# Every second weight load of the late FFN issued from ScalarE's queue instead of SyncE's

## The chip, the cores and the metric

The kernel runs on the 8 cores of one Trainium2 chip. Every core runs the same program on its own rows and its own copy of all weights; the cores exchange nothing. The time is the device time of the slowest core in microseconds (us).

## The reference

One step of a one-layer encoder on 512 prompt frames and 8 streams of 16 frames, in fp32, with width D = 2048. What matters here is its last part, the FFN of width 5632, whose three weight matrices are 2048x5632, 2048x5632 and 5632x2048:

```
hf = rmsnorm(x, p['g_pre_ffn'])
ff = (jax.nn.silu(hf @ p['w_gate']) * (hf @ p['w_up'])) @ p['w_down']
x = x + rmsnorm(ff, p['g_post_ffn'])
```

Before it stand the input projection, the two token mixers (mLSTM and S5) and the output projection `w_out`. The change doesn't touch them.

## The kernel before

**Work of a core.** Each core owns 64 prompt rows and the 16 rows of one stream: 80 rows (`TO`). In the FFN those 80 rows are the stationary operand and the weights stream through TensorE, so a core must read every weight of the FFN from HBM once.

**Units.** The weights come in units. Units 0 to 51 belong to the projections and `w_out`, units 52 (`U_FFN`) to 191 to the FFN: for each block b of the hidden width 16 units of `w_gate`, 16 of `w_up`, then 16 (or 12) of `w_down`. A unit is 128 rows of a matrix by 2048 columns (1024 KB). Block 2 is narrower, so its gate and up units, 148 to 179, have 1536 columns (768 KB). The units by stage are: gate 52 to 67, up 68 to 83, down 84 to 99; gate 100 to 115, up 116 to 131, down 132 to 147; gate 148 to 163, up 164 to 179, down 180 to 191.

**Path of a unit.** A DMA brings it into one of 13 buffers `raw`. ScalarE rounds it to fp32r in two halves (`hi`, L1164), VectorE subtracts that from the original in two halves (`lo`, L1569, in place of `raw`), and TensorE multiplies hi by hi, hi by lo and lo by hi of the rows (`wide_unit`, L658): 12 matmuls of 512 columns for a unit of 2048 columns, 9 for a narrow one. TensorE counts finished units in the semaphore `unit_done`. A wait for the value n is over when units 0 to n - 1 are done. There are three `hi` buffers: `hi(n + 2)` is made in ScalarE's turn n, which begins when unit n - 1 is done, while TensorE works on unit n.

**Order of the loads.** `RAW3_SLOT` gives each unit from 32 on its buffer and `RAW3_BEFORE` the unit that held it before. In the late FFN that is the unit 13 earlier: unit 77 takes the buffer of 64, unit 191 that of 178. SyncE (SP) issues all units in their order, each after the wait of L568:

```
                elif n >= U_GLU:
                    sp.wait_ge(unit_done, RAW3_BEFORE[n] + 1)
                sp.dma_start(as_unit(raw_of(n)[:, 0:512 * banks_of(n)], k), src).then_inc(raw_loaded(n), 16)
```

**Between up and down.** After the last up unit VectorE multiplies the hidden banks (`hidden_bank`, L2032), TensorE turns them (L1113), ScalarE and VectorE split them (L1526, L2037), and only then the down units begin. VectorE's program has `lo` of the first down unit ahead of `hidden_bank`. ScalarE's own queue issues seven small DMAs in the whole kernel before, none of them in the FFN.

Of the kernel before, what the change touches and what calls it, by code (L numbers as in the profile page):

```python
# [53 lines left out]
U_GLU, U_OUT, U_FFN = 32, 36, 52  # L54
# [74 lines left out]
N_UNITS = U_FFN  # L129
# [12 lines left out]
RAW3_SLOT, RAW3_BEFORE = {}, {}  # L142
_ring = [(_slot, None) for _slot in range(RAW3 - len(RAW3_JOIN))]
for _n in range(U_GLU, N_UNITS):
    RAW3_SLOT[_n], RAW3_BEFORE[_n] = (RAW3_JOIN[_n], None) if _n in RAW3_JOIN else _ring.pop(0)
    _ring.append((RAW3_SLOT[_n], _n))


def banks_of(n):

    stage, b, k = FFN_UNIT.get(n, (None, 0, 0))
    return BLOCK_BANKS[b] if stage in ("gate", "up") else 4
# [21 lines left out]
def build(nc, a, o):  # L174
# [59 lines left out]
    def raw_of(n):  # L234
        return (raw1 if n < U_GLU else raw3)[raw_slot(n)]
# [119 lines left out]
    with ExitStack() as ctx:  # L355
# [91 lines left out]
        def unit_source(n):  # L447

            if n < U_S5:
                return rows_of(w_in, 4 * P * (n - U_K), QK // 2), 4  # L450
            if n < U_V:
                c, j = divmod(n - U_S5, 4)
                return rows_of(w_in, 4 * P * j, COL_U + 512 * c), 4
            if n < U_GLU:
                kind, i = VO_ORDER[n - U_V]
                c, j = divmod(i, 4)
                return rows_of(w_in, 4 * P * j, {"v": COL_V, "o": COL_OG, "q": 0}[kind] + 512 * c), 4
            if n < U_OUT:
                c, j = divmod(n - U_GLU, 2)
                return rows_of(w_glu, 4 * P * j, 512 * c), 4  # L460
            if n < U_FFN:
                k = OUT_TILES[n - U_OUT]
                return w_out[P * k:P * (k + 1), :].unsqueeze(1), 1
            stage, b, k = FFN_UNIT[n]
            if stage == "down":
                row = UNIT * b + P * k
                return w_down[row:row + P, :].unsqueeze(1), 1
            cols = slice(UNIT * b, UNIT * b + 512 * BLOCK_BANKS[b])
            return (w_gate if stage == "gate" else w_up)[P * k:P * (k + 1), cols].unsqueeze(1), 1

        def as_unit(t, k):
            return t.rearrange("p (k n) -> p k n", k=k)

        def raw_loaded(n):
            return (raw1_loaded if n < U_GLU else raw3_loaded)[raw_slot(n)]
# [66 lines left out]
        @block.sync  # L542
        def _(sp):
            def load(n):

                src, k = unit_source(n)
                if RAW1 <= n < U_GLU:
                    sp.wait_ge(unit_done, n - RAW1 + 1)
                elif U_GLU <= n < U_GLU + len(RAW3_AFTER):

                    sp.wait_ge(unit_done, RAW3_AFTER[n - U_GLU])
                    if n == U_GLU + len(RAW3_AFTER) - 1:

                        sp.wait_ge(y_done, BLOCKS)
                        sp.wait_ge(c0_turned, 1)
                elif n in RAW3_JOIN and n < U_FFN:

                    sp.wait_ge(ob_ready, 2)
                    sp.wait_ge(unit_done, U_OUT)
                elif n in RAW3_JOIN:  # L560

                    sp.wait_ge(cp_done, 2)
                    sp.wait_ge(cs_done, 1)
                    if n == U_FFN + 20:
                        sp.wait_ge(rows_stored, 32)
                        sp.wait_ge(out_stored, 16 * OUT_SMALL)
# [4 lines that stand above are left out]
            def small(dst, src):  # L571
                sp.dma_start(dst, src).then_inc(small_loaded, 16)  # L572

            def rows(t):
                sp.dma_start(xrow[t][0:ROWS[t], :], x_rows[P * t:P * t + ROWS[t], :]).then_inc(rows_loaded[t], 16)  # L575

            rows(0)
            load(0)
            rows(1)
            load(1)  # L580
            for t in range(2, TT):
                rows(t)
            load(2)
            small(rows_in[R_CONV:R_CONV + CONV, :], a["w_conv"][0])
            for r, name in ((R_BCONV, "b_conv"), (R_BGLU, "b_glu"), (R_GMH, "g_mh"), (R_S5D, "s5_d")):
                small(rows_in[r:r + 1, :], a[name])
            small(rows_in[R_HIST:NROWS, :], a["state_conv"][0, 0])
            for r, name in ((4, "s5_lam_re"), (5, "s5_lam_im")):
                small(dis[:, r, :], a[name][0].rearrange("(a g) p -> a (g p)", g=2))
            small(ldt[:, 0, :], a["s5_log_dt"][0].rearrange("(a g) -> a g", g=2))  # L590
            for r in range(2):
                small(b_in[:, r, :, :], s5_b[r][0].rearrange("(a g) p i -> (g p) a i", g=2))
                small(cn[:, r, :, :], s5_c[r][0].rearrange("(k q) i p -> (q i) k p", q=8))
                small(s5_io[:, r, :], s5_state[r][0, 0].rearrange("(a g) p -> a (g p)", g=2))
            small(bgate[0:4, :], a["b_igate"].rearrange("o h -> h o"))
            small(bgate[32:36, :], a["b_fgate"].rearrange("o h -> h o"))
            small(m0s[:], a["state_mlstm_m"][0].rearrange("b h -> h b"))
            small(n_in[:], a["state_mlstm_n"][0, 0])
            small(gate_w[:], cols_of(w_in, COL_GATE, 8))
            for n in range(RAW1, U_S5 + 6):  # L600
                load(n)


            sp.wait_ge(lam_ready, 1)
            sp.wait_ge(silu_done, H)
            sp.wait_ge(gates_stored, 32)
            for g in range(2):
                sp.dma_start((r_li, r_lf)[g][:], gate_dram[g]).then_inc(gates_loaded, 16)
            sp.dma_start(r_pad[:], a["pad_rows"]).then_inc(gates_loaded, 16)
            for n in range(U_S5 + 6, U_FFN + 12):  # L610
                load(n)
            sp.wait_ge(mix_normed, 4)
            sp.dma_start(g_post[:], a["g_post_ffn"].broadcast_to((TO, D))).then_inc(g_last_loaded, 16)
            for n in range(U_FFN + 12, N_UNITS):
                load(n)
            for c in range(4):
                if c < 3:
                    sp.wait_ge(y_ready, c + 1)
                else:
                    sp.wait_ge(y_last_ready, 1)  # L620
                sp.dma_start(o["y_own"][:, 512 * c:512 * (c + 1)], xres[:, 512 * c:512 * (c + 1)]
                             ).then_inc(rows_stored, 16)
            sp.wait_ge(out_stored, 16 * OUT_SMALL)
            sp.wait_ge(rows_stored, 16 * (2 + 4))
# [519 lines left out]
        def _(act):  # L1144
# [376 lines left out]
            for stage, b in FFN_ORDER:  # L1521
                banks = 4 * b
                if stage == "turn":
                    for c in range(BLOCK_BANKS[b]):
                        act.wait_ge(h_turned, banks + c + 1)
                        act.activation(h_hi[:, 4 * c:4 * c + 4, :],  # L1526
                                       psum[:, 4 + c, 0:4 * TO].rearrange("p (k n) -> p k n", k=4),
                                       ACT.Copy).then_inc(h_hi_ready, 1)
                    continue
                if stage == "up":  # L1530
                    first = FFN_FIRST["gate", b]
                    for c in range(BLOCK_BANKS[b]):
                        if c < BLOCK_BANKS[b] - 1:
                            act.wait_ge(banks_done, BANKS_DONE["gate", b] + c + 1)
                        else:
                            act.wait_ge(unit_done, first + KT)
                        if b:
                            act.wait_ge(h_turned, banks - 4 + c + 1)
                        act.activation(hid[:, 512 * c:512 * (c + 1)], psum[0:TO, 4 + c, :],  # L1539
                                       ACT.Silu).then_inc(sg_ready, 1)  # L1540
                for n in range(FFN_FIRST[stage, b], FFN_FIRST[stage, b] + (KT if stage != "down" else 4 * BLOCK_BANKS[b])):
                    act.wait_ge(unit_done, n)
                    if n + 2 < N_UNITS:
                        hi(n + 2)
                    if n == FFN_FIRST["down", NFB - 1]:

                        act.activation(stat[0:TO, 0, 4:5], ones[0:TO, :], ACT.Sqrt)
# [742 lines left out]
```

## Time and profile before

| | us |
|---|---|
| median of 3 runs (963.54 to 967.12) | 964.53 |
| the profiled execution | 961.75 |
| span of its slowest core (core 1) | 960.0 |
| spans of the eight cores | 944.0 to 960.0 |
| first FFN matmul of core 1 | about 558 |
| last FFN matmul of core 1 | about 948 |

The profile is that of core 1. In its section 2 the span is cut into 40 slices of 24 us. The FFN fills the slices from the 24th on. In the rows "PE" is TensorE's matmuls, "SPq" and "ACTq" are the instruction queues of SyncE and ScalarE, in which DMAs are issued, and q1, q10 and q0 are the DMA queues that SyncE, ScalarE and GpSimd fill.

### The profile page before, as it was taken

The page shows a single profiled execution, that of the slowest core. Times are in us where ns is not written, and L with a number is a line of the kernel's source. Part 1 is how long each engine was busy: PE and PEld are TensorE (multiplying, and loading weights), DVE is VectorE, ACT ScalarE, POOL GpSimd, SP SyncE. Part 2 cuts the span into 40 slices and gives each one's busy share as a digit, 9 for nine tenths or more (in the row PEclk, how much of TensorE's full clock was granted, in tenths as well). Part 3 has the DMA queues.
Part 4 walks back from the last instruction along what each step waited for, and adds up shares of the span by engine and source line. Part 5 has one row for each costly group of instructions (what it writes and reads, how often), then busy time and mean ns, then how long its engine had stood idle before and what let it go on. Part 6 is the DMA issues. An engine that isn't in the chain of part 4 may idle for free.

```text
span 960.0 us, 11633 instructions; the slowest of 8 cores (944.0 to 960.0 us)
## 1 busy us (share of the span) xinstructions
PE 867.6 (90%) x4512; PEld 621.8 (65%) x4512; DVE 654.1 (68%) x857; ACT 506.2 (53%) x666; POOL 242.9 (25%) x447
## 2 busy tenths in 40 slices
PE   1499999999989898888899999999999989999895
PEld 1377899889766675656556766566666656655463
DVE  1562577366326977548676698789888888878775
ACT  1542424243223352422775657876777766667663
POOL 0000494218974979881000100000000000000001
PEclk9899999999999998989999889999999999999988
DMA  9974227642152334875999989999999999999991
GB/s 142 180 83 135 45 44 69 65 59 75 44 88 89 88 118 124 133 113 150 329 344 305 341 272 338 342 345 331 339 343 344 322 346 344 328 335 340 335 363 44
DMA packets 56545, 205.80 MB, mean 214 GB/s; under 512 B 16041, under 2 KB 16245, under 8 KB 39642
## 3 DMA queue, kind: packets, MB, share of 16 engines
q1 hardware_dynamic: 55246, 199.84, 72.7%
q0 software_dynamic: 1056, 4.13, 1.6%
q10 hardware_dynamic: 188, 1.09, 0.3%
q8 instruction: 35, 0.57, 0.2%
q14 instruction: 20, 0.16, 0.1%
HBM read 203.23 MB, written 1.82 MB: 214 GB/s over the span
## 4 chain that ended last, share of the span: by engine, by line
PE 63%; DMA 12%; DVE 11%; SPq 7%; ACT 5%; issue 2%; POOL 0%; POOLq 0%; ACTq 0%; DVEq 0%
PE psum L658 36%; PE psum L691 16%; DMA raw<-in_w_in 7%; SPq L572 5%; PE psum L672 4%; DVE lo L1569 4%; DMA raw<-in_w_up 3%; DMA raw<-in_w_gate 2%; ACT hi L1164 2%; SPq L575 1%; PE psum L701 1%; DVE ud_lo L1706 1%; PE psum L746 1%; PE psum L737 1%; PE psum L755 1%
## 5 line engine op out<-in xcount | busy, mean ns | idle before, releaser
L1569 DVE TENSOR_TENSOR lo<-raw,hi 128x1024 fp32r<-128x1024 f32 (+1 forms) x384 | 443.1, 1197 | 209.5 <-ACT hi L1164 208.5
L1164 ACT ACTIVATE hi<-raw 128x1024 fp32r<-128x1024 f32 (+1 forms) x384 | 371.1, 1016 | 220.7 <-PE psum L658 93.7
L691 PE MATMUL psum<-hi,xt_hi 128*128 128x512 f32 x320 | 136.3, 426 | 23.2 <-DVE lo L1569 14.3
L658 PE MATMUL psum<-hi,ht_hi 128*80 128x512 f32 x352 | 139.8, 397 | 6.8 <-ACT hid L1539 3.5
L658 PE MATMUL psum<-lo,ht_hi 128*80 128x512 f32 x352 | 138.8, 394 | 0.0
L658 PE MATMUL psum<-hi,ht_lo 128*80 128x512 f32 x352 | 138.7, 394 | 0.0
L691 PE MATMUL psum<-hi,xt_lo 128*128 128x512 f32 x320 | 130.6, 408 | 0.0
L691 PE MATMUL psum<-lo,xt_hi 128*128 128x512 f32 x320 | 129.3, 404 | 0.0
L2241 POOL TENSOR_TENSOR xres<-xres,mix 80x512 f32<-80x512 f32 x3 | 4.2, 1403 | 393.6 <-DVE mix L2065 393.6
L691 PEld LDWEIGHTS psum<-hi,xt_hi 128*128 128x128 f32 x320 | 78.1, 244 | 36.9 <-DVE lo L1569 11.0
L691 PEld LDWEIGHTS psum<-lo,xt_hi 128*128 128x128 f32 x320 | 77.9, 243 | 9.0
L691 PEld LDWEIGHTS psum<-hi,xt_lo 128*128 128x128 f32 x320 | 78.3, 245 | 7.5
L658 PEld LDWEIGHTS psum<-hi,ht_hi 128*80 128x80 f32 x352 | 52.3, 149 | 41.1 <-DVE lo L1569 6.8
L658 PE MATMUL psum<-hi,h_hi 128*80 128x512 f32 x176 | 71.0, 403 | 3.1 <-DVE h_lo L2037 3.1
L658 PEld LDWEIGHTS psum<-lo,ht_hi 128*80 128x80 f32 x352 | 52.4, 149 | 29.4 <-issue 0.5
L658 PE MATMUL psum<-lo,h_hi 128*80 128x512 f32 x176 | 70.8, 402 | 0.0
L658 PE MATMUL psum<-hi,h_lo 128*80 128x512 f32 x176 | 70.8, 402 | 0.0
L658 PEld LDWEIGHTS psum<-hi,ht_lo 128*80 128x80 f32 x352 | 52.3, 149 | 27.9 <-issue 0.4
L658 PEld LDWEIGHTS psum<-hi,h_hi 128*80 128x80 f32 x176 | 26.8, 152 | 18.5 <-DVE h_lo L2037 3.6
L672 PE MATMUL psum<-hi,xt_hi 128*80 128x512 f32 (+1 forms) x80 | 33.3, 416 | 5.8 <-DVE lo L1569 5.8
L658 PEld LDWEIGHTS psum<-lo,h_hi 128*80 128x80 f32 x176 | 26.8, 152 | 15.2 <-issue 1.2
L658 PEld LDWEIGHTS psum<-hi,h_lo 128*80 128x80 f32 x176 | 26.7, 152 | 15.0 <-issue 1.2
(395 smaller groups left out, 1129.9 us busy)
## 6 DMA issues: line engine op xcount, KB each, us to landing
raw<-in_w_down SPq DMA_DIRECT2D x44, 1024.0 KB, 28.2
raw<-in_w_in SPq DMA_DIRECT2D x32, 1024.0 KB, 9.4
raw<-in_w_gate SPq DMA_DIRECT2D x32, 1024.0 KB, 20.3
raw<-in_w_up SPq DMA_DIRECT2D x32, 1024.0 KB, 19.6
raw<-in_w_out SPq DMA_DIRECT2D x16, 1024.0 KB, 16.4
raw<-in_w_gate SPq DMA_DIRECT2D x16, 768.0 KB, 26.0
raw<-in_w_up SPq DMA_DIRECT2D x16, 768.0 KB, 24.7
xrow<-in_x_rows SPq DMA_DIRECT2D x4, 1024.0 KB, 32.2
```

The source lines that it names most:

```text
L572: sp.dma_start(dst, src).then_inc(small_loaded, 16)
L575: sp.dma_start(xrow[t][0:ROWS[t], :], x_rows[P * t:P * t + ROWS[t], :]).then_inc(rows_loaded[t], 16)
L658: m = pe.matmul(psum[0:TO, banks[c], :], row_tiles[rp][:, tile, :], w[wp][:, 512 * c:512 * (c + 1)], start=(first and wp == 0 and rp == 0) ...
L672: m = pe.matmul(out, rows[rp][:, k0 + k, cols], w[wp][:, 512 * k:512 * (k + 1)], start=(first and k == 0 and wp == 0 and rp == 0), stop=(l ...
L691: m = pe.matmul(psum[:, V_BANK[t], :], rows(rp, 4 * j + k, t), w[wp][:, 512 * k:512 * (k + 1)], start=(j == 0 and k == 0 and wp == 0 and r ...
L701: m = pe.matmul(psum[0:3 * DSEQ, V_BANK[PT], :], xs[:, 2 * j + k // 2, first:first + 3 * DSEQ], w[wp][:, 512 * k:512 * (k + 1)], start=(j ...
L737: m = pe.matmul(psum[:, OWN_BANK[h], 0:HALF], gate_parts[:, GP * k:GP * k + P], xt[rp][:, k, HALF * h:HALF * (h + 1)], start=(k == 0 and r ...
L746: m = pe.transpose(psum[:, r, P * q:P * (q + 1)], bpw[k % 2][:, r, q, :], ident[:])
L755: m = pe.matmul(psum[64 * b:64 * b + 64, 1, STEPS * g:STEPS * (g + 1)], u_row[i // 4][:, first:first + GI, :].rearrange("p i q -> p (i q)" ...
L1164: act.activation(hi_of(n)[:, half], raw_of(n)[:, half], ACT.Copy).then_inc(hi_ready, 1)
L1569: dve.tensor_tensor(lo_of(n)[:, half], raw_of(n)[:, half], hi_of(n)[:, half].bitcast(F32), ALU.subtract).then_inc(lo_ready, 1)
L1706: m = dve.tensor_tensor(ud_lo[k % 2][rows, q, :], u_own[rows, k, :], ud_hi[k % 2][rows, q, :].bitcast(F32), ALU.subtract)
```

## The change

From unit 77 on (the 26th of the FFN) every odd unit, 58 in all (77, 79, ... 191), is taken out of SyncE's loop. ScalarE issues it in its turn `RAW3_BEFORE[n] + 1`, right after that turn's wait for `unit_done`, and ahead of the turn's `hi`. It is the same value of the same semaphore for which SyncE waited. Sizes, buffers, sources and semaphores of the loads are unchanged.

```diff
+ACT_LOADS = {n: RAW3_BEFORE[n] + 1 for n in range(U_FFN + 25, N_UNITS, 2)}
...
             for n in range(U_FFN + 12, N_UNITS):
-                load(n)
+                if n not in ACT_LOADS:
+                    load(n)
...
                 for n in range(FFN_FIRST[stage, b], FFN_FIRST[stage, b] + (KT if stage != "down" else 4 * BLOCK_BANKS[b])):
                     act.wait_ge(unit_done, n)
+                    for late, turn in ACT_LOADS.items():
+                        if turn == n:
+                            src, k = unit_source(late)
+                            act.dma_start(as_unit(raw_of(late)[:, 0:512 * banks_of(late)], k), src
+                                          ).then_inc(raw_loaded(late), 16)
                     if n + 2 < N_UNITS:
                         hi(n + 2)
```

Of the 58 units 42 have 1024 KB and 16 have 768 KB. In a row below, the number after `raw_` is the buffer.

SyncE's queue, where units 76 to 84 are loaded, before:

```order
L569 DMA raw_11_93<-in_w_up 128x2048 [waits unit_done]
L569 DMA raw_9_91<-in_w_up 128x2048 [waits unit_done]
L569 DMA raw_0_82<-in_w_up 128x2048 [waits unit_done]
L569 DMA raw_1_83<-in_w_up 128x2048 [waits unit_done]
L569 DMA raw_2_84<-in_w_up 128x2048 [waits unit_done]
L569 DMA raw_10_92<-in_w_up 128x2048 [waits unit_done]
L569 DMA raw_3_85<-in_w_up 128x2048 [waits unit_done]
L569 DMA raw_4_86<-in_w_up 128x2048 [waits unit_done]
L569 DMA raw_5_87<-in_w_down 128x2048 [waits unit_done]
```

and in the changed kernel, whose lines stand 3 lower:

```order
L572 DMA raw_11_93<-in_w_up 128x2048 [waits unit_done]
L572 DMA raw_0_82<-in_w_up 128x2048 [waits unit_done]
L572 DMA raw_2_84<-in_w_up 128x2048 [waits unit_done]
L572 DMA raw_3_85<-in_w_up 128x2048 [waits unit_done]
L572 DMA raw_5_87<-in_w_down 128x2048 [waits unit_done]
```

Units 77, 79, 81 and 83 (buffers 9, 1, 10 and 4) are gone from it; SyncE has no other work in this stretch.

ScalarE's queue, where it rounds units 66 to 69 (turns 64 to 67), before:

```order
L1164 ACTIVATE hi_1_109<-raw_1_83 128x1024 [waits unit_done,raw3_loaded1]
L1164 ACTIVATE hi_1_109<-raw_1_83 128x1024
L1164 ACTIVATE hi_2_110<-raw_2_84 128x1024 [waits unit_done,raw3_loaded2]
L1164 ACTIVATE hi_2_110<-raw_2_84 128x1024
L1164 ACTIVATE hi_0_108<-raw_10_92 128x1024 [waits unit_done,raw3_loaded10]
L1164 ACTIVATE hi_0_108<-raw_10_92 128x1024
L1164 ACTIVATE hi_1_109<-raw_3_85 128x1024 [waits unit_done,raw3_loaded3]
```

and in the changed kernel:

```order
L1168 ACTIVATE hi_1_109<-raw_1_83 128x1024 [waits unit_done,raw3_loaded1]
L1168 ACTIVATE hi_1_109<-raw_1_83 128x1024
L1550 DMA raw_9_91<-in_w_up 128x2048 [waits unit_done]
L1168 ACTIVATE hi_2_110<-raw_2_84 128x1024 [waits unit_done,raw3_loaded2]
L1168 ACTIVATE hi_2_110<-raw_2_84 128x1024
L1168 ACTIVATE hi_0_108<-raw_10_92 128x1024 [waits unit_done,raw3_loaded10]
L1168 ACTIVATE hi_0_108<-raw_10_92 128x1024
L1550 DMA raw_1_83<-in_w_up 128x2048 [waits unit_done]
L1168 ACTIVATE hi_1_109<-raw_3_85 128x1024 [waits unit_done,raw3_loaded3]
```

The loads of units 77 and 79 now stand in turns 65 and 67, each behind the `hi` of the turn before and ahead of its own turn's.

## Rows read from the trace of the kernel before

**Rows 1.** The page: TensorE's and DMA's busy tenths and DMA rate in 40 slices.

```profile
PE   1499999999989898888899999999999989999895
DMA  9974227642152334875999989999999999999991
GB/s 142 180 83 135 45 44 69 65 59 75 44 88 89 88 118 124 133 113 150 329 344 305 341 272 338 342 345 331 339 343 344 322 346 344 328 335 340 335 363 44
```

**Rows 2.** Stretches of core 1: window, its length, busy time by engine, clock, DMA share, GB/s.

```profile
3.00:9.00 6.00, 0.00 (x0) 0.00 (x0) 0.00 (x0) 0.20 (x1) 0.05 (x2) 1.00 0.90 258
520.00:532.00 12.00, 12.00 (x67) 9.53 (x66) 6.43 (x9) 4.65 (x6) 0.00 (x0) 0.81 1.02 257
536.00:546.00 10.00, 8.50 (x46) 5.82 (x45) 5.17 (x8) 7.61 (x15) 3.04 (x6) 1.00 1.00 412
560.00:562.00 2.00, 2.00 (x7) 1.22 (x6) 2.00 (x3) 0.00 (x0) 0.00 (x0) 0.61 0.88 258
600.00:620.00 20.00, 18.64 (x81) 11.75 (x80) 15.95 (x14) 16.25 (x19) 0.00 (x0) 1.00 0.99 343
840.00:920.00 80.00, 72.13 (x298) 43.43 (x297) 62.13 (x70) 54.67 (x71) 0.00 (x0) 0.96 1.00 336
```

**Rows 3.** Timeline of ScalarE: start, us, what, idle before it and its releaser.

```profile
625.14 2.01 ACT L1164 ACTIVATE hi<-raw 128x1024 fp32r<-128x1024 f32 x2 [0.73 <-PE psum L658]
769.88 2.01 ACT L1164 ACTIVATE hi<-raw 128x1024 fp32r<-128x1024 f32 x2 [1.26 <-DMA raw<-in_w_up]
840.83 1.58 ACT L1164 ACTIVATE hi<-raw 128x1024 fp32r<-128x1024 f32 x2 [1.10 <-DMA raw<-in_w_gate]
```

**Rows 4.** One load each, units 78, 128, 180: issue, then issue to landing.

```profile
L569 SPq DMA_DIRECT2D raw<-in_w_up x1: 328/328/328, 598.6 to 598.6; - x1
DMA to landing us min/median/max: 14.9/14.9/14.9
...
L569 SPq DMA_DIRECT2D raw<-in_w_up x1: 327/327/327, 741.0 to 741.0; - x1
DMA to landing us min/median/max: 28.8/28.8/28.8
...
L569 SPq DMA_DIRECT2D raw<-in_w_down x1: 877/877/877, 881.5 to 881.5; - x1
DMA to landing us min/median/max: 25.5/25.5/25.5
```

**Rows 5.** The chain that ended last, from unit 179 to the end: start, us, what.

```profile
903.48 2.32 PE psum L658 x9
...
907.12 1.07 ACT hi L1164
...
908.22 0.98 DVE lo L1569
...
910.49 1.87 DVE hid L2032 x3
...
913.96 34.10 PE psum L658 x135
```

**Rows 6.** DMA queues in 520:532 (two rows) and in 3:9 (two rows): packets, MB, share.

```profile
q1 hardware_dynamic: 215, 1.57, 52.4%
q0 software_dynamic: 216, 1.51, 49.8%
...
q1 hardware_dynamic: 91, 0.75, 51.4%
q10 hardware_dynamic: 98, 0.80, 38.2%
```

**Rows 7.** Time in the queue of one issue, ns min/median/max: SyncE's loads, ScalarE's first.

```profile
L569 SPq DMA_DIRECT2D raw<-in_w_down x44: 327/328/3671, 616.8 to 906.9; - x44
...
L1167 ACTq DMA_DIRECT2D gbc<-in_g_pre_mix x1: 415/415/415, 0.7 to 0.7; - x1
```

## The prediction

> **What bounds the kernel now.** I read the page first [rows 1]. TensorE is busy 90% of the span, which alone would say that it is the bound. But from the 20th slice to the 39th (456 to 936 us) the DMA engines are busy all the time at about 340 GB/s, without one free slice. So two things run at almost the same pace, and one has to ask stretch by stretch which is waited for. ScalarE's timeline tells it [rows 3]: at 625.14 it starts a `hi` and had waited 0.73 us for TensorE; at 769.88 it had waited 1.26 us for a weight, and at 840.83 again 1.10 us. The single loads say the same [rows 4]. Unit 78 landed at 598.6 + 14.9 = 613.5, while ScalarE rounded unit 77 only at 625.14 and 78 one turn of 2.01 + 0.73 = 2.74 us later, at 627.9: 14.4 us to spare. Unit 128 landed at 741.0 + 28.8 = 769.8 and its `hi` started at 769.88: nothing to spare. Between them lie 50 units in 156.3 us, 3.13 us each, where TensorE wants one every 2.74 us. From there to unit 180, which landed at 881.5 + 25.5 = 907.0, come 20 full units and 32 of three quarters, the time of 44 full ones in 137.2 us: 3.12 us again. So t = 3.12 us is the price of a full unit on the DMA side all the way, and the 13 buffers are a lead that is used up around unit 125.
>
> The end hangs on a landing [rows 5]: unit 180 lands at 907.0, its `hi` starts at 907.12, its `lo` at 908.22, VectorE can begin the hidden banks only behind that (910.49), TensorE starts the down units at 913.96 and then runs 34.10 us without a wait. **Whatever makes unit 180 land later by x makes the kernel end later by x**, and a later landing of the odd units 181 to 191 costs nothing until their own lead is gone.
>
> **The change part by part.**
>
> Removed: 58 issues on SyncE, whose queue does nothing else. One takes 0.33 us and up to 3.7 us when much is in flight [rows 7]; nothing waits for SyncE, so this gives 0.
>
> Added: 58 issues on ScalarE. The nearest row is its own first DMA, 0.42 us [rows 7]; the bounds are 0.33 and 3.7 us. At 0.42 us that is 24 us of ScalarE's time. In the TensorE-bound stretch two turns leave 2 x 0.73 = 1.5 us, and an issue comes once in two turns. Moreover `hi(n + 2)` is needed a whole unit after TensorE's next one begins, so a delay of 0.4 us reaches nobody. In the narrow stage a pair of turns has 2 x 2.34 = 4.7 us for 2 x 1.58 + 0.42 = 3.6 us. Cost 0. If the cover is gone (3.7 us an issue) it does cost; that is a rival below.
>
> Moved: the time at which odd loads are asked for. The condition is the same `unit_done` value, and ScalarE stands at it in its turn, at most one `hi` late (2 us), or some us late where it waits for a weight. With a dozen units of lead the issue time itself is worth nothing.
>
> What is really changed is the **order in which the bytes are brought**. Before, one queue delivered 77, 78, 79 ... in the order of need. Now two queues are open at once, and the question is how the 16 engines divide themselves. In 520 to 532 us, q1 and GpSimd's q0 were both backed up and moved 215 and 216 packets, and in 3 to 9 us q1 and q10 moved 91 and 98 [rows 6]: equal shares, whatever each queue has waiting. Now take 598.6 us, when SyncE issues unit 78. Before, it landed 14.9 us later, behind what was in flight and behind 77. Without 77 its own queue still has 14.9 - 3.1 = 11.8 us of work up to and with 78; at half speed this takes 23.6 us, and 78 lands at 622.2, 8.7 us later than before. ScalarE's queue starts empty. Unit 77, issued at 595.9, overtakes everything and lands in 8 or 9 us. With one odd unit every 5.5 us and 6.2 us of service at half speed ScalarE's queue is nearly always at work from there: up to 622.2 it brings almost 4 units, 77, 79, 81 and most of 83, of which 77 was due before 78 anyway. About 3 odd units have jumped ahead; I take 2.5, since the queue is dry once for a moment (ScalarE reaches unit 81's turn only after its Silu work) and a load's fixed time isn't halved. After that both queues get one unit per pair and deliver one per pair, so the lead of the odd units stays what it was at the start, and **every even unit lands 2.5 t = 7.8 us late** while odd ones land early. The total is unchanged: the DMA engines stay busy and still end near 939.
>
> Up to about unit 100 the spare time pays for that (14.4 us at unit 78, 0.29 us less with each unit). From there, at about 700 us instead of 765, `hi` of each even unit waits for its data and the odd one behind it never does. At unit 180 (even) nothing is spare. What has jumped ahead of it are 181, 183 and half of 185, full units, so it lands at about 914.8, TensorE starts the down units at about 921.8, and their even loads, 6.2 us apart against 5.5 of TensorE, still come in time, since from 180 on each starts with several us of lead (the last even one lands near 939 and is needed near 947).
>
> **Sum** against the profiled execution: 961.75 + 0 (SyncE) + 0 (ScalarE) + 7.8 = 969.6 us. The median shown is 2.8 us above the profiled execution, so on the median 964.53 + 7.8 = **972.3 us**, 0.8% slower. Bounds of the one term: no fewer than 0 (equal order kept), no more than the whole 11.8 us that stood in SyncE's queue.
>
> **The rate of the mix** is the unknown of the sum; it isn't a term, since I take 0. Against two queues speaks that 520 to 532 ran at 257 GB/s where 600 to 620 with one queue ran at 343 [rows 2]; but one queue alone ran at 258 in 560 to 562, when it carried an 80-row transfer, as GpSimd's were in 520 to 532. So that is the shape and not the second queue. 3 to 9 us (258) is the start of the kernel and tells little. For more speed speaks 412 GB/s in 536 to 546 with one queue: the engines can do more, but one queue asked for it. Each per cent of rate over the 311 us from 596 to 907 is 3.1 us.
>
> The Trainium skill ("DMA: Bandwidth & Descriptors", section "Issuing engines are not separate DMA queues") says that DMAs issued by different engines interleave on the same 16 DMA engines and that this saves only the issuer's time. The 343 GB/s of [rows 2] and the equal packet counts agree with it. By that sentence alone the sum would be 0 and the time 964.5 us, which is the first rival; by the rows on sharing and the backlog it is 972.3.
>
> **The rivals.**
> 1. *The order hardly changes* (0 to 4 us, 964 to 968.5). Mechanism: ScalarE's issue stands behind a `hi` that waits for its own data, so its queue runs dry between issues, SyncE's then gets the full rate, and the lead of the odd units melts from 2.5 to about one. For it: from unit 100 on ScalarE does wait in such turns. Against: a unit issued a few us late still finds about two odd ones in its queue. 25%.
> 2. *More than the forecast* (976 to 985). The mixed stream is 1 to 3% slower (3 to 9 us more), or the shares aren't equal and the other queue falls behind too. 98 to 91 in [rows 6] leaves room for some inequality. 16%.
> 3. *ScalarE is held in its issue* (about 978). If what held SyncE for up to 3.7 us [rows 7] counts both queues together, an issue of 3 us makes a pair of turns 4.0 + 3.0 = 7.0 us against 6.2: 0.8 us for some 8 pairs is 6 us more. Against: fewer units are in flight, since odd ones land early. 3%.
> 4. *Faster* (958 to 961). Two queues keep more reads in flight and the rate goes up by more than 2.5%, which is where it makes good the 7.8 us. The whole gain is bounded: in 840 to 920 TensorE is idle 7.9 us [rows 2], of which 3 to 4 are the pause between up and down that no data removes. So 4, at most 6 us. For it: 412 GB/s. 6%.
>
> **How the numbers follow.** The forecast has 50%, with its own range 968 to 977. About 0.5% (4.8 us) is what a measurement of this kernel tells from no change. Of the forecast 85% lies above it; with rivals 2 and 3 slower has 0.62. Same has the rest of the forecast and most of rival 1: 0.31. Faster has rival 4 and a little of rival 1: 0.07. The range 962 to 982 leaves out most of rival 4 and the far end of rival 2.
>
> **What the changed profile would show.** q10 with about 7,600 packets; ScalarE's issues at 0.33 to 0.5 us; odd loads landing 7 to 18 us after issue where the even ones of the same stage take 23 to 34; `hi` waiting on every second unit from about 700 us; DMA share still 1.0 and 340 GB/s; the chain going through the landing of 180, near 915. I am wrong if the even units land as soon as before, if GB/s between 620 and 900 differs by more than 2%, or if ScalarE's issues take over 1 us.

## The result: 0.72% slower, by the landing of the even units

The changed kernel took 970.36 us (median of 7 executions, 968.57 to 971.84) against 963.76 us for the kernel before in its 7 (962.57 to 967.12). The ratio is 1.0072, with an interval of 1.0059 to 1.0084: between 5.7 and 8.1 us more, 6.9 in the middle. The forecast was 972.3 us, or 7.8 us more, on a median before of 964.53 us; on the 963.76 us above the same 7.8 would have given 971.6. Medians count all executions, while ratios and intervals leave out those in which the cores of half the chip ran at a lower clock and took longer. The profiled execution of the changed kernel took 971.84 us with a span of 970.0 us on its slowest core, core 4, which the rows below are of.

The page of the changed kernel answers to [rows 1]: busy tenths of TensorE and of the DMA engines, the DMA rate in 40 slices, and the two hardware queues with packets, MB and share.

```profile
PE   1599999999989888879899999999999989999795
DMA  8975227651344263784999999999999999999980
GB/s 149 170 81 133 45 45 74 59 86 44 61 73 128 55 137 110 113 120 124 346 332 297 347 298 329 344 346 328 337 343 338 328 340 347 327 335 340 329 317 27
...
q1 hardware_dynamic: 46894, 143.21, 55.5%
q10 hardware_dynamic: 8540, 57.72, 17.4%
```

The DMA engines still have no free slice and still move about 340 GB/s. 57.7 MB have gone over to q10, ScalarE's queue. In the FFN's slices two digits of TensorE's row have changed: a 9 for an 8 in the 33rd, a 7 for an 8 in the 38th. The page alone hardly shows the change.

The windows of core 4 answer to [rows 2]: window, its length, busy time of the engines, clock, DMA share, GB/s.

```profile
600.00:620.00 20.00, 18.25 (x80) 11.54 (x79) 15.26 (x14) 15.88 (x18) 0.00 (x0) 1.00 1.01 340
640.00:840.00 200.00, 192.44 (x842) 122.25 (x841) 165.87 (x151) 139.06 (x147) 0.00 (x0) 0.99 0.99 337
840.00:920.00 80.00, 73.63 (x313) 45.25 (x311) 59.62 (x67) 52.78 (x70) 0.00 (x0) 1.00 1.00 334
```

The middle window for the kernel before, which was not shown above:

```profile
640.00:840.00 200.00, 196.35 (x862) 125.71 (x861) 169.80 (x155) 142.64 (x151) 0.00 (x0) 0.99 1.00 337
```

Over 200 us both kernels move 337 GB/s, and TensorE works 3.9 us less in the changed one, at the same clock. So the bytes come as fast as before, and TensorE waits for them all the same. That points to bytes that come in another order; the single loads below show it.

How the two queues divided the DMA engines from 640 to 740 us, core 4 (packets, MB, share):

```profile
q10 hardware_dynamic: 2318, 16.89, 49.5%
q1 hardware_dynamic: 2318, 16.86, 49.4%
```

The same count to the packet. The Trainium skill ("DMA: Bandwidth & Descriptors", section "Queues, rings and completion order") says that each of the 16 engines goes round the queues that have work for it, packet by packet; the trace agrees.

The loads that ScalarE issued (time in its queue, ns min/median/max; the last line is issue to landing):

```profile
L1550 ACTq DMA_DIRECT2D raw<-in_w_down x22: 334/334/335, 624.5 to 918.0; - x22
L1550 ACTq DMA_DIRECT2D raw<-in_w_up x20: 334/334/370, 600.5 to 888.3; - x20
L1550 ACTq DMA_DIRECT2D raw<-in_w_gate x16: 334/334/335, 671.4 to 851.9; - x16
...
DMA to landing us min/median/max: 11.3/19.0/26.6
```

Each issue costs ScalarE 0.33 us and none was held. Single loads of core 4 answer to [rows 4]: units 77 and 181 by ScalarE, 78 and 180 by SyncE (first the issue, then issue to landing).

```profile
L1550 ACTq DMA_DIRECT2D raw<-in_w_up x1: 370/370/370, 600.5 to 600.5; - x1
DMA to landing us min/median/max: 11.5/11.5/11.5
...
L572 SPq DMA_DIRECT2D raw<-in_w_up x1: 328/328/328, 603.2 to 603.2; - x1
DMA to landing us min/median/max: 21.4/21.4/21.4
...
L572 SPq DMA_DIRECT2D raw<-in_w_down x1: 328/328/328, 890.3 to 890.3; - x1
DMA to landing us min/median/max: 27.5/27.5/27.5
...
L1550 ACTq DMA_DIRECT2D raw<-in_w_down x1: 334/334/334, 892.7 to 892.7; - x1
DMA to landing us min/median/max: 19.3/19.3/19.3
```

Unit 78 takes 21.4 us where it took 14.9. Unit 181 was asked for 2.4 us after unit 180 and lands at 912.0, 5.8 us before it (890.3 + 27.5 = 917.8).

ScalarE's timeline answers to [rows 3]. It shows the first waits for a weight (start, us, what, idle before it and its releaser):

```profile
727.05 2.01 ACT L1168 ACTIVATE hi<-raw 128x1024 fp32r<-128x1024 f32 x2 [1.15 <-PE psum L662]
729.90 2.01 ACT L1168 ACTIVATE hi<-raw 128x1024 fp32r<-128x1024 f32 x2 [0.84 <-DMA raw<-in_w_gate]
732.13 0.33 ACTq L1550 DMA_DIRECT2D raw<-in_w_up  x1
732.56 2.01 ACT L1168 ACTIVATE hi<-raw 128x1024 fp32r<-128x1024 f32 x2 [0.65 <-PE psum L662]
735.86 2.01 ACT L1168 ACTIVATE hi<-raw 128x1024 fp32r<-128x1024 f32 x2 [1.29 <-DMA raw<-in_w_gate]
737.69 0.33 ACTq L1550 DMA_DIRECT2D raw<-in_w_up  x1
738.12 2.01 ACT L1168 ACTIVATE hi<-raw 128x1024 fp32r<-128x1024 f32 x2 [0.25 <-issue]
741.75 2.01 ACT L1168 ACTIVATE hi<-raw 128x1024 fp32r<-128x1024 f32 x2 [1.61 <-DMA raw<-in_w_up]
```

Every second `hi` is released by a landing, after ScalarE has idled 0.84, 1.29, 1.61 us; the one between is not. The first of them is unit 112.

The end of the chain that ended last answers to [rows 5] (start, us, what):

```profile
911.93 1.07 ACT hi L1168
...
917.90 1.07 ACT hi L1168
...
918.99 0.98 DVE lo L1578
...
921.27 1.87 DVE hid L2041 x3
...
924.74 33.45 PE psum L662 x135
```

The `hi` at 917.90 is that of unit 180, 0.1 us after its landing. From the landing to TensorE's down units it is 924.74 - 917.8 = 6.9 us, as in the kernel before (913.96 - 907.0 = 7.0).

Two cores of two executions differ by some us for other reasons, so the landings were also averaged. **The table that the experiments use**: mean of the eight cores of each kernel's trace, time from the first FFN matmul. The kernel before has unit 78 landed at 55.3 us, 128 at 210.7, 180 at 347.9, 181 at 350.9, TensorE's first down unit at 354.8, the last landing at 380.9, the end at 399.9. The rows are differences to it in us.

```
kernel                     78    79   128   129   180   181   down  last   end
the change               +6.8  -2.7  +6.9  -1.3  +7.1  -1.2  +7.1  +1.4  +7.2
odd, one turn later      +4.5  +0.6  +4.7  +1.2  +5.0  +1.5  +4.9  +1.3  +4.7
odd, two turns later     +0.5  +3.6  +1.0  +4.5  +1.3  +5.1  +4.3  +1.4  +4.3
odd, four turns later    -3.0  +7.4  -4.2  +8.8  -2.6  +9.1  +8.2  +1.1  +7.9
odd from unit 65         +2.2  +2.9  +2.9  +3.6  +2.9  +3.5  +3.2  +1.9  +3.2
odd from unit 149        +0.5  +0.1  +0.9  +0.8 +11.2  -4.2 +11.2  +1.2 +11.5
all 115 from unit 77     +0.1  +0.3  +0.1  +0.1  +0.3  +0.4  +1.5  +0.2  +1.2
probes, 64 words, ACT    +0.6  +0.5  +7.9  +7.9 +14.1 +14.3 +14.1 +11.3 +14.0
probes, 16 words, ACT    +0.1  +0.2  +8.8  +8.7 +14.2 +14.3 +14.7 +10.5 +15.7
probes, 64 words, SyncE  +0.5  +0.5  +6.0  +5.9 +11.9 +11.9 +12.4  +9.8 +13.2
gain of the last norm    -1.0  -1.1  -0.7  -0.7  -1.3  -1.4  +0.4  +0.5   0.0
```

In the first row the even units are 7 us late from unit 78 to unit 180, the odd ones 1 to 3 us early, and the stream as a whole ends 1.4 us later.

### The profile page after: what moved, and what is told of

Read it like the earlier page. It is cut to its first block, busy times and chain, and to the rows that moved or that the text cites. A ratio compares the mean times of both kernels' runs of the same rounds, so it can differ in the third digit from the quotient of the medians.

```text
span 970.0 us, 11633 instructions; the slowest of 8 cores (948.6 to 970.0 us)
## 1 busy us (share of the span) xinstructions
PE 870.7 (90%) x4512; PEld 625.1 (64%) x4512; DVE 653.1 (67%) x857; ACT 504.3 (52%) x666; POOL 239.3 (25%) x447
## 3 DMA queue, kind: packets, MB, share of 16 engines
q10 hardware_dynamic: 8540, 57.72, 17.4%
## 4 chain that ended last, share of the span: by engine, by line
PE 59%; DMA 16%; DVE 10%; SPq 7%; ACT 6%; issue 2%; POOL 0%; POOLq 0%; ACTq 0%; DVEq 0%
PE psum L662 31%; PE psum L695 16%; DMA raw<-in_w_in 7%; DMA raw<-in_w_up 6%; SPq L575 5%; DVE lo L1578 4%; PE psum L676 4%; ACT hi L1168 3%; DMA raw<-in_w_gate 3%; PE psum L705 1%; SPq L578 1%; DVE ud_lo L1715 1%; PE psum L741 1%; PE psum L750 1%; DVE ud_hi L1711 1%
## 5 line engine op out<-in xcount | busy, mean ns | idle before, releaser
L695 PE MATMUL psum<-hi,xt_hi 128*128 128x512 f32 x320 | 138.6, 433 | 27.7 <-DVE lo L1578 19.4
L695 PE MATMUL psum<-hi,xt_lo 128*128 128x512 f32 x320 | 132.8, 415 | 0.0
L695 PE MATMUL psum<-lo,xt_hi 128*128 128x512 f32 x320 | 131.6, 411 | 0.0
```

Source lines behind the costliest of these rows:

```text
L695: m = pe.matmul(psum[:, V_BANK[t], :], rows(rp, 4 * j + k, t), w[wp][:, 512 * k:512 * (k + 1)], start=(j == 0 and k == 0 and wp == 0 and r ...
```

## The experiments

Each line of code below stands against the changed kernel's `ACT_LOADS = {n: RAW3_BEFORE[n] + 1 for n in range(U_FFN + 25, N_UNITS, 2)}` unless it says otherwise. Ratios are to the kernel before on the same chip.

### The odd units asked for later: one, two and four turns

If the loss is the order of the bytes, it must shrink when the odd units are asked for later, with the same 58 issues on the same engine, and then turn into lateness of the odd ones.

```
-ACT_LOADS = {n: RAW3_BEFORE[n] + 1 for n in range(U_FFN + 25, N_UNITS, 2)}
+ACT_LOADS = {n: RAW3_BEFORE[n] + 3 for n in range(U_FFN + 25, N_UNITS, 2)}
```

> The changed kernel with one edit: ScalarE issues each of its 58 loads two turns later (turn RAW3_BEFORE + 3 in place of + 1). Same loads, same two queues, same number of issues. Theory A (order): the price of the change is that about 2 odd units jump ahead of every even one, because ScalarE's queue started empty while SyncE's had 4 units waiting. Two turns later is 2 x 2.75 = 5.5 us later, about 1.8 units less of service at half speed (6.2 us each) for that queue, so the lead shrinks to nearly 0 and even and odd units land almost together: about 1 to 3 us over the kernel before, ratio 1.001 to 1.003. Rival B (cost of the issues on ScalarE): 58 issues as before, ratio stays 1.007. Rival C (the mixed stream is slower, or hampers something): stays 1.007, and asking later can only add to it.

Measured: 966.71 us against 962.50, 1.0036 (1.0022 to 1.0050). Unit 180 came down from 7.1 to 1.3 us late, while unit 181 went from 1.2 early to 5.1 late. The end is 4.3 us late. So 58 loads issued by ScalarE cost half as much when nothing but the turn is changed, and with all 58 issues still there the rest is again a lateness of landings. What is waited for has changed sides, as the chain that ended last shows (core 6, start, us, what):

```profile
886.43 22.32 DMA raw<-in_w_up
...
908.77 1.06 ACT hi L1168
...
911.14 2.34 PE psum L662 x9
...
913.88 1.87 DVE hid L2041 x3
...
917.34 33.99 PE psum L662 x135
```

It is an `up` load, unit 179, that lands last in the chain here and no longer a `down` load, unit 180.

Four turns later:

```
+ACT_LOADS = {n: RAW3_BEFORE[n] + 5 for n in range(U_FFN + 25, N_UNITS, 2)}
```

> The changed kernel, with ScalarE's loads issued four turns later (RAW3_BEFORE + 5). Theory A (order): 11 us later overshoots; now the even units jump ahead of the odd ones by about 1.5 to 2 units, and the odd ones land 5 to 8 us late: ratio 1.006 to 1.009, with hi waiting on the odd units instead of the even ones. Price against delay is then a V with its low point near two turns. Rivals B and C: 1.007 as without delay, or, if a later request simply costs what it is late, more than 1.007 and more than two turns' by 5.5 us, on a rising line.

Measured: 969.80 us, 1.0073 (1.0058 to 1.0088). Unit 180 lands 2.6 us earlier than before the change, units 179 and 181 9 us later, and the end is 7.9 us late. Two kernels with the same ratio, this one and the change, lose their time on opposite units.

One turn later:

```
+ACT_LOADS = {n: RAW3_BEFORE[n] + 2 for n in range(U_FFN + 25, N_UNITS, 2)}
```

> The changed kernel with ScalarE's loads issued one turn later (RAW3_BEFORE + 2). Without delay even units were 6.9 us late and odd ones about 1.2 early, with two turns 0.8 and 4.3 us late. Theory A (order): half way, even units about 3.8 us late and odd ones about 1.5, so the end, which hangs on unit 180, is 3.5 to 4 us late: ratio about 1.004, the flat bottom of the V. Two queues that share the engines have each unit half a unit's time or more in service beside the next one, so the bottom isn't 0. Rival (each turn of delay takes the same off the price): half way between 1.0072 and 1.0036, 1.0054.

Measured: 968.65 us against 963.46, 1.0049 (1.0032 to 1.0066). The interval holds both figures that were set against each other, so the total alone does not decide. The landings lie in their place between the neighbours: 180 at +5.0, 181 at +1.5. In the two steps from `+ 1` to `+ 3` and on to `+ 5` the even units gain 5.8 us for two turns and 3.9 for the next two, and the odd ones lose 6.3 and 4.0. The lowest of these four ends lies at `+ 3` and is not 0. A likely reason is that both queues take half each, so neither unit of a pair is through as soon as a lone one would be.

### Only the loads from unit 149 on

```
+ACT_LOADS = {n: RAW3_BEFORE[n] + 1 for n in range(U_FFN + 97, N_UNITS, 2)}
```

> The changed kernel, but ScalarE takes over only from unit 149 on: 22 loads in place of 58. Theory A (order): SyncE's queue has then some 8 units waiting, nothing has any spare time there, and ScalarE's queue starts empty, so within some 10 units about 2 or more odd ones have jumped ahead, and the end hangs on unit 180 as before: the price is the full one or a bit more, 7 to 9 us, ratio 1.007 to 1.009. Rivals B and C: a price per issue or per byte is 22/58 of 6.9 us, 2.6 us, ratio 1.003.

Measured: 973.57 us against 962.50, 1.0116 (1.0099 to 1.0133). That is more than expected, and it is the clearest run against a cost by the issue: 22 loads moved cost 11.1 us where 58 cost 6.9. The `gate` loads of the narrow stage on the slowest core show it (queue, size, us to landing):

```profile
raw<-in_w_gate SPq DMA_DIRECT2D x8, 768.0 KB, 33.9
raw<-in_w_gate ACTq DMA_DIRECT2D x8, 768.0 KB, 10.4
```

ScalarE's go past a backlog of nine or ten units. In the traces before, 9 to 10 units were in flight when unit 150 was asked for. The direction was expected, the size was not; the backlog at this handover is more than twice that at unit 77, where 4 units were in flight.

### From unit 65 on

The opposite case, 64 loads, handed over while little is in flight.

```
+ACT_LOADS = {n: RAW3_BEFORE[n] + 1 for n in range(U_FFN + 13, N_UNITS, 2)}
```

> The changed kernel, but ScalarE takes over already from unit 65, 64 loads in place of 58. At that time SyncE's queue has much less waiting: a load landed 7.5 to 8.3 us after its issue there, against 15 us at unit 77. Theory A (order), if the lead of the odd units is set by what waited at the handover and kept: 8.3 less 3.1 of the odd unit, less the 2 to 3 us that a load takes in an empty queue beyond its bytes, leaves 2 to 4 us of lateness of the even units: ratio 1.002 to 1.004. Theory A', if the lead isn't set there but grows by itself towards two units while ScalarE stays well supplied: 1.007 as in the changed kernel. Rival B (price per issue): 64/58 of 6.9, 1.008.

Measured: 965.90 us against 963.46, 1.0028 (1.0018 to 1.0039). 64 loads, the most of the three alternating kernels, cost the least. Unit 180 is 2.9 us late. This also bounds the cost of the issues from above: all 64 of them together cannot be worth more than the 3.2 us by which this kernel ends late.

Three handovers and what they cost at unit 180: 1 or 2 units in flight, 2.9 us; 4 units in flight, 7.1 us; 9 to 10 units in flight, 11.2 us. The more is in flight, the later unit 180 lands, but not in proportion, and not all of it is overtaking. In the kernel from unit 65 on the odd units are as late as the even ones (+3.5 and +2.9): neither kind has gained on the other, and it is 3 us late all the same. So the number came as expected, but not for the reason given, odd units that overtake. The table splits the two parts. The mean of the lateness of units 180 and 181 is 3.0 to 3.5 us in all six kernels that use both queues at once, and 0.4 us with all 115 loads on ScalarE. What the handover and the turn set is the difference between the two: 8.3 us in the change, 3.5, -3.8 and -11.7 one, two and four turns later, -0.6 from unit 65 and 15.4 from unit 149. The end is late by about the later of the two kinds. So of the 7.1 us some 3 come with two queues at work at all, and some 4 with the order between them. What the 3 us are made of was not measured. Equal shares can account for half of a full unit, 1.6 us (an estimate: when one unit lands, the other queue's is on average half done), and at units 78 and 79 the mean is only 2.1 us; the rest grows along the stream.

### All 115 loads from unit 77 on by ScalarE

```
+ACT_LOADS = {n: RAW3_BEFORE[n] + 1 for n in range(U_FFN + 25, N_UNITS)}
```

> The changed kernel with all 115 loads from unit 77 on issued by ScalarE, odd and even. Theory A (order): SyncE's queue runs out after unit 76, and from then on one queue delivers in the order of need, so nothing is late: 0, ratio 0.999 to 1.001, if ScalarE isn't held. But a single queue again has up to 11 units in flight, where SyncE was held up to 3.7 us an issue in the kernel before; ScalarE has 0.75 us of spare time in a turn, so if it is held like that in the bound stretches it costs up to 5 us (ratio to 1.005) and the issues show it by more than 1 us each. Rival B (cost of the issues on ScalarE): twice the issues, ratio 1.014. Rival C (two queues mixed): one queue, ratio 1.000.

Measured: 964.69 us against 962.50, 1.0022 (1.0009 to 1.0035). With one queue at a time the order is that of need again, and no landing in the table is more than 0.4 us late. That ScalarE issues, that it issues behind its waits, or that q10 is used, is therefore not what costs 7 us. What is left, 2.2 us by the medians and 1.2 us at the end of the traces, comes from the issues themselves. In this kernel they are held (core 5, time in the queue):

```profile
L1550 ACTq DMA_DIRECT2D raw<-in_w_down x44: 334/334/3388, 621.6 to 912.2; - x44
L1550 ACTq DMA_DIRECT2D raw<-in_w_up x39: 334/335/2377, 600.4 to 885.5; - x39
```

and the timeline of ScalarE on core 5 shows what that does to the rounding beside it:

```profile
771.08 1.73 ACTq L1550 DMA_DIRECT2D raw<-in_w_down  x1
772.92 1.06 ACT L1168 ACTIVATE hi<-raw 128x1024 fp32r<-128x1024 f32 x1 [2.18 <-issue]
773.84 1.12 ACTq L1550 DMA_DIRECT2D raw<-in_w_down  x1
...
782.16 3.39 ACTq L1550 DMA_DIRECT2D raw<-in_w_down  x1
...
909.74 2.28 ACTq L1550 DMA_DIRECT2D raw<-in_w_down  x1
912.12 1.06 ACT L1168 ACTIVATE hi<-raw 128x1024 fp32r<-128x1024 f32 x1 [0.86 <-issue]
```

The last two lines are at the place where the end is decided. On this core unit 180 landed at 910.7, while ScalarE stood in an issue until 912.0, and the unit's `hi` began at 912.12. On the eight cores that `hi` began 1.1 to 1.6 us after the landing, against 0.07 us in the kernel before and in the change, and the landing itself was 0.3 us late: together the 1.5 us of the table's "down".

Counted over all traces but the probes' below, from unit 80 on, the load itself included: an issue took over 0.4 us only when its own queue had 10 or more loads in flight. SyncE's 306 such issues (eight cores) of the kernel before are gone in the changed one, though the two queues together had up to 11 in flight, since neither had more than 6. In this experiment ScalarE has 228.

### Probes: a tiny DMA in place of each moved load

To price ScalarE's issue by itself, SyncE kept every load and ScalarE issued, at the same 58 places, a DMA of 64 words.

```
-                if n not in ACT_LOADS:
-                    load(n)
+                load(n)
...
-                            act.dma_start(as_unit(raw_of(late)[:, 0:512 * banks_of(late)], k), src
-                                          ).then_inc(raw_loaded(late), 16)
+                            act.dma_start(probe[64 * (i % 2):64 * (i % 2) + 64, i // 2:i // 2 + 1], w_gate[0:64, 0:1], allow_slow_non_contiguous=True
+                                          ).then_inc(probed, 16)
```

> The kernel before, with every weight load on SyncE as before, and in ScalarE's loop at the 58 places of the change a DMA of 64 single words into an unused tile. It prices the issue by itself: same queue, same places, no weight moved. Theory A (order): 58 issues of about 0.34 us in turns that have 0.75 us to spare; ratio 0.999 to 1.001, and loads land as in the kernel before. Rival B (cost of the issues on ScalarE): 1.007, or a good part of it. The tiny packets themselves take under 0.1 us a time on each DMA engine.

Measured: 978.75 us against 963.46, 1.0157 (1.0139 to 1.0174). A clear miss: the kernel with 15 KB more to bring (58 x 64 x 4 bytes) is the slowest of all. Units 180 and 181 are 14 us late alike, so this is another mechanism than the order of the loads. Two kernels were to say which.

The same with 16 words, which tells a price by the packet from one by the DMA:

> The kernel before with 58 tiny DMAs on ScalarE as in the probe of 64 words, but of 16 words each: one data packet per DMA engine in place of four. With 64 words the kernel was 15 us slower, although ScalarE's issues (0.47 us) held nothing: the weights themselves landed slower, 3.20 us a unit in place of 3.10. Theory A (order; the issue itself is free, the tiny packets of a second queue are what slows the stream): with a fourth of the data packets, 32 in place of 80 with the semaphore's, the loss shrinks to 2 to 6 us, ratio 1.002 to 1.006. Rival B (cost of the issues on ScalarE): the number of issues is unchanged, so 1.013 to 1.016.

Measured: 977.47 us against 962.91, 1.0138 (1.0093 to 1.0184); unit 180 is 14.2 us late. A quarter of the words costs the same, so the price is not by the word. A miss too.

The 64 words issued by SyncE, behind each odd load, with nothing on ScalarE:

```
+                if n >= U_FFN + 25 and n % 2:
+                    sp.dma_start(probe[64 * (i % 2):64 * (i % 2) + 64, i // 2:i // 2 + 1], w_gate[0:64, 0:1], ...).then_inc(probed, 16)
```

> The kernel before with the same 58 DMAs of 64 words, issued by SyncE right behind the odd weight units, in the same queue as the weights. If tiny packets slow the stream wherever they stand: ratio again about 1.015 and 3.2 us a unit. If the loss comes from a second queue breaking into the first one's packets: 1.000 to 1.003. Rival B (cost of the issues on ScalarE): 1.000.

Measured: 975.87 us against 962.91, 1.0137 (1.0090 to 1.0184); unit 180 is 11.9 us late. So it is neither ScalarE nor a second queue, but the tiny DMA in the stream. (In the last two traces cores 0 and 1 had a lower granted clock than the rest, 0.93 to 0.94, in the last one cores 2 and 3 too; on cores 4 to 7 alone unit 180 is 15.3 and 12.0 us late.)

Where the time went shows at the end of the stream. From 900 to 950 us in 40 slices, busy tenths and GB/s of the DMA engines, first in the kernel before (core 1):

```profile
DMA  9999999999999999999979999999940000000000
GB/s 344 300 328 334 347 315 354 354 288 321 315 315 301 328 347 347 347 341 360 374 269 374 360 419 433 426 426 426 433 203 26 0 0 0 0 0 0 0 0 0
```

then with 58 probes of 64 words (core 2, the slowest):

```profile
DMA  9999999999999999999999999999998545443221
GB/s 382 292 320 343 318 382 329 295 321 323 305 298 344 331 354 346 349 338 341 302 295 413 321 360 387 420 426 426 452 380 341 249 210 216 184 184 144 118 85 72
```

and with 16 words (core 1, where it shows most clearly; on core 0, the slowest, 98 to 26 GB/s go on for 10 us):

```profile
DMA  9999999999999999322222221111100000000000
GB/s 298 306 347 315 341 315 354 321 321 354 374 341 374 301 354 354 151 105 111 105 105 105 111 105 66 52 52 52 52 13 0 0 0 0 0 0 0 0 0 0
```

In the kernel before all 16 engines are through within about 3 us (from 433 to 26 GB/s). With probes of 16 words, full work stops at 920 us, and then a quarter of the rate, 105 of 426 GB/s or 4 engines of 16, goes on for 10 us and half of that for 5 more. Read so, the engines had fallen out of step, and a unit lands only when the last of them has brought its part. The rates agree with that: from 600 to 900 us the eight cores of this kernel still moved 337 to 339 GB/s, against 338 to 339 before, which explains 1 or 2 of the 14 us; with 64 words on ScalarE it was 334 to 335, some 4 us. The Trainium skill ("DMA: Bandwidth & Descriptors", section "Two DMAs through the same engine are not ordered") says that nothing orders DMAs across the 16 engines, and the trace agrees. Why a tiny DMA holds up some engines more than others stays open; so does what an issue on ScalarE costs when measured alone, which the probes were meant to tell. The bound from the kernel that starts at unit 65 stands in for it.

### The last norm's gain behind the weights

Against the kernel before, not the change. One small load ahead of unit 64 was moved to the end of the stream, to see whether an earlier start of the weights is worth anything.

```
             sp.wait_ge(mix_normed, 4)
             sp.dma_start(g_post[:], a["g_post_ffn"]...)      (these two lines)
             for n in range(U_FFN + 12, N_UNITS):             (now stand behind this loop)
                 load(n)
```

> The kernel before with one load moved in SyncE's order: the 80-row load of the last norm's gain (640 KB, L613), which is needed only at the very end, goes from ahead of unit 64 to behind unit 191. It tests the same rule from the other side: what counts is which bytes stand ahead of unit 180. Theory A (order): 640 KB at the 258 GB/s of such a load are 2.5 us less ahead of every unit from 64 on, and the end hangs on unit 180: 2 to 2.5 us faster, ratio 0.9975. The gain then lands near 942 us and is wanted near 951. Rival (the end is set by TensorE and not by what lands): 1.000.

Measured: 962.78 us against 962.91, 0.9991 (0.9962 to 1.0019), which holds both 1 and what was hoped for. In the table the landing of 180 is 1.3 us earlier, but TensorE starts the down units 0.4 us later, and the end is where it was. Two cores make this mean. On cores 2 and 3 of this trace the granted clock was 0.92 from 600 to 900 us, against 0.99 to 1.00 on the others, and TensorE started the down units 13.4 and 14.5 us after the landing, in place of 6.9: there it was TensorE that set the end. On the other six the landing, the start of the down units and the end are all 2.2 us earlier than on the same cores before, which is what was hoped for. One trace and a total that cannot be told from no change do not prove it; no version that I ran clearly beats the kernel before.

## Why the prediction came out right, and which steps were off

**Right.** The stream is the bound, and its rate was almost unchanged: 337 GB/s over 200 us in both kernels. The last load lands 1.4 us later, over 380 us. SyncE's part was worth 0: its held issues vanished and nothing came of it. ScalarE's 58 issues were worth 0 within what can be measured: 0.33 us each, never held, and the landings explain the whole loss. The kernel whose only difference is the turn of these issues loses 4.3 us in place of 7.2, and the one with 22 of them loses 11.5. The shares were equal (2,318 packets each). The even units land late and the odd ones early, the wait sits on every second `hi`, and from the landing of unit 180 to the end nothing moved: +7.1 us at the landing, +7.1 at the first down unit, +7.2 at the end.

By the rule of the Trainium skill that was weighed ahead of the run ("DMA: Bandwidth & Descriptors", section "Issuing engines are not separate DMA queues"), issuing from a second engine only saves the issuer's time. For the rate the trace agrees, 337 GB/s both times; the 343 GB/s that the prediction named beside it was the rate of one queue and could not tell. That nothing but the issuer's time changes does not hold here: the interval of 5.7 to 8.1 us excludes 0, and the measurement decides.

**Off in size.** The step that was mis-sized is the one that said that 2.5 odd units jump ahead of each even one, 2.5 x 3.12 = 7.8 us. Measured were 7.1 us in all, and the overtaking was smaller than forecast. At unit 180 two odd units, 181 (912.0) and 183 (918.0), were in ahead of it (917.8) or with it, and 185 was not: 2.0 x 3.1 = 6.2 us. At unit 78 it was the same. It landed at 624.6, and by then ScalarE's queue had brought 77, which was due anyway, 79, and at the same moment 81 (613.4 + 11.3 = 624.7), but nothing of "most of 83", which was asked for at 619.0 (unit 81, core 4):

```profile
L1550 ACTq DMA_DIRECT2D raw<-in_w_up x1: 335/335/335, 613.4 to 613.4; - x1
DMA to landing us min/median/max: 11.3/11.3/11.3
```

SyncE's backlog was also through sooner than forecast: unit 78 took 21.4 us and not 23.6. The remaining 0.9 us the sum had at 0. It is not a stream that falls behind unit by unit: the even units were 6.8 us late at unit 78 already. What it is stays open. The kernel from unit 65 on, in which neither kind gains on the other and which is 3 us late all the same, shows that two queues at work cost something beyond the overtaking, and the sum had no term for it. That the forecast came within 1 us is in part luck: 2.5 units ahead where 2 were made good for the missing term.

**Off in detail, with no effect on the sum.** Unit 77 landed 11.5 us after its issue, not 8 or 9, so the odd units are only 1 to 3 us early. The first wait for a weight came at unit 112 and 730 us, not near unit 100 and 700 us; this core's FFN also began some 3 us later (561.5 against 558.1), and a lateness of 7.1 is paid for longer out of the lead than one of 7.8. q10 has 8,540 packets, not 7,600: each of the 58 loads has 16 short packets beside its 128, and 58 x 144 + 188 = 8,540.

**The rivals.** The first, that the lead of the odd units melts while ScalarE waits, is refuted by the table: the even units are 6.8 us late at unit 78, 6.9 at 128 and 7.1 at 180. The odd ones lose a little of their lead, from 2.7 to 1.2 us early, but the even ones gain nothing by it. The second, a stream slower by 1% or more or unequal shares, is refuted by the windows and by the 2,318 packets of either queue. The third, ScalarE held in its issue, is refuted in the change and real elsewhere: its premise, that both queues are counted together, is false, and the kernel with all 115 loads on ScalarE shows what a held issue does to it (1.0022). The fourth, a faster stream from two queues, did not come: 337 GB/s, no more.

## What to carry to other kernels

Where one queue brings weights in the order of need and is backed up, a second queue for every other load brings no more bytes; it starts empty, is served equally, and so its loads overtake, and the more is in flight at the moment of the handover, the later the loads that stayed land, until the end. If a stream has to be divided, do it where little is in flight, which here still cost 3 us, or move all of it. And put no tiny DMA into a stream that is the bound, not as a probe either.

## What the runs showed of the hardware

- The limit that holds an issue counts per queue. From 10 loads in flight in its own queue on, an issue can take several us in place of 0.33: up to 4.7 us on SyncE (the kernel before, eight cores) and 4.9 on ScalarE (all 115 loads on it); up to 11 loads over two queues, at most 6 in each, held none.
- Two hardware queues that were both busy landed a pair of 1 MB loads 3.0 to 3.5 us later on average than one queue did, at the same 337 GB/s, in all six kernels with both queues.
- A 1 MB load costs its issuer the same on both engines, 0.334 us on ScalarE and 0.328 on SyncE.
- 58 DMAs of 16 or 64 words within some 320 us of saturated loads made units land 12 to 14 us late, while the bytes moved per us fell by 0.4 to 1.3%. At the end of the stream a part of the engines goes on alone for 10 us and more (105 of 426 GB/s).
